# The residual update's sum on GpSimd instead of VectorE

### Which function is being tuned?

```python
def rms_norm(t, g):
    tf = t.astype(jnp.float32)
    y = tf * lax.rsqrt(jnp.mean(tf * tf, axis=-1, keepdims=True) + EPS)
    return (y * g.astype(jnp.float32)).astype(t.dtype)

for layer in range(DEPTH):
    ...
    h = h + gate1 * rms_norm(y, g_mix_post[layer])
    hn = rms_norm(h, g_ffn_pre[layer]) * (1 + scale2) + shift2
    y = conv_ffn(hn, ffn_w_up[layer], ffn_w_dw[layer], ffn_b_dw[layer], ffn_w_down[layer])
    h = h + gate2 * rms_norm(y, g_ffn_post[layer])
```

### What does the change do?

The addition of h leaves `dve_update` and becomes `pool_add` on GpSimd, with the same operands, the same waits and the same semaphore. In the output projection and in both feed-forward parts GpSimd runs all 32 of them at the end of its own work; in the Conformer stage addition i-2 follows the copy of tile i.

```diff
--- before.py
+++ after.py
@@ -1566,10 +1566,16 @@
                     dve.wait_ge(rs_o.h, rs_o.at(i - 1))
                 dve.scalar_tensor_tensor(out=self.tmp[i % 2][:], in0=self.y(i), scalar=self.small[i % 3][:, 2:3],
                                          in1=self.gg[:], op0=ALU.mult, op1=ALU.mult).then_inc(rs_t.h, 1)
-                dve.wait_ge(rs_h[i % 4].h, rs_h[i % 4].dma(i // 4 + 1))
-                dve.wait_ge(rs_t.h, rs_t.at(i + 1))
-                dve.tensor_tensor(out=self.hin[i % 4][:], in0=self.hin[i % 4][:], in1=self.tmp[i % 2][:], op=ALU.add
-                                  ).then_inc(rs_o.h, 1)
+
+            def pool_add(self, i):
+                pool.wait_ge(rs_h[i % 4].h, rs_h[i % 4].dma(i // 4 + 1))
+                pool.wait_ge(rs_t.h, rs_t.at(i + 1))
+                pool.tensor_tensor(out=self.hin[i % 4][:], in0=self.hin[i % 4][:], in1=self.tmp[i % 2][:], op=ALU.add
+                                   ).then_inc(rs_o.h, 1)
+
+            def pool_steps(self):
+                for i in range(32):
+                    self.pool_add(i)
 
             def dve_norm(self, i):
                 dve.wait_ge(nm_rs.h, nm_rs.at(i + 1))
@@ -1667,10 +1673,14 @@
                 def dve_op():
                     rs.dve_steps()
 
+                def pool_op():
+                    rs.pool_steps()
+
                 sp_op()
                 pe_op()
                 act_op()
                 dve_op()
+                pool_op()
                 rs.close()
                 barrier()
 
@@ -2155,6 +2166,10 @@
                         pool.tensor_copy(out=u4[i % 2][:].rearrange("p k (q m) -> p k q m", q=8),
                                          in_=u3T[i // 8 % 3][:, :, :, 16 * (i % 8):16 * (i % 8 + 1)]
                                          ).then_inc(cb_u4.h, 1)
+                        if i >= 2:
+                            rs.pool_add(i - 2)
+                    rs.pool_add(30)
+                    rs.pool_add(31)
 
                 def fetch(b):
```

### Where does the old version spend its time?

One profiled execution on the slowest core, in us unless ns is written; L12 is line 12 of the kernel. 1 busy time (PEld: TensorE's weight loads), 2 busy tenths in 40 slices (PEclk: granted clock), 3 DMA queues, 4 the chain that ended last, 5 costly groups with the idle time before them and its releaser, 6 DMA issues.

```text
span 4460.7 us, 64887 instructions; the slowest of 8 cores (4431.7 to 4460.7 us)
## 1 busy us (share of the span) xinstructions
PE 3613.4 (81%) x20021; PEld 1745.0 (39%) x20021; DVE 2748.0 (62%) x3636; ACT 2066.2 (46%) x3544; POOL 920.1 (21%) x1033
## 2 busy tenths in 40 slices
PE   4454498967529998699999999899208799999999
PEld 1101244422216663355555444344103355555444
DVE  3333685246536668788888644354449788888322
ACT  0134633135306667666666444334347666666211
POOL 1000000000150000144444200335122244444000
PEclk9998599959855559899999999899659899999999
DMA  5686413368763206555544465334676434424565
GB/s 73 121 204 168 109 17 52 87 205 276 245 188 90 63 2 189 147 91 95 93 84 69 126 179 170 89 106 126 199 212 185 133 73 78 77 59 83 138 179 144
DMA packets 469770, 560.33 MB, mean 126 GB/s; under 512 B 177296, under 2 KB 395224, under 8 KB 452121
## 3 DMA queue, kind: packets, MB, share of 16 engines
q1 hardware_dynamic: 272426, 462.85, 33.7%
q0 software_dynamic: 197008, 93.34, 16.2%
HBM read 426.57 MB, written 206.10 MB: 142 GB/s over the span
## 4 chain that ended last, share of the span: by engine, by line
PE 51%; DVE 20%; DMA 15%; issue 6%; ACT 4%; SPq 2%; POOL 2%; DVEq 1%; ACTq 0%; POOLq 0%
PE psall L1827 14%; PE psall L1804 14%; PE psall L1996 5%; DMA hbuf<-c_rs_h 3%; DVE f_g L1868 3%; DMA hbuf<-o_rs_h 3%; DVE f_u L1868 3%; DVE f_u L1871 3%; DVE f_g L1871 3%; PE psall L737 3%; DMA BdK<-f_stg 2%; DVE p_t L679 2%; PE psall L389 2%; POOL yS L1234 1%; PE psall L2008 1%
## 5 line engine op out<-in xcount | busy, mean ns | idle before, releaser
L1804 PE MATMUL psall<-hnT,f_wg 128*128 128x458 bf16 (+1 forms) x3168 | 678.9, 357 | 17.1 <-DMA f_wu<-ffn_w_up 17.1
L1804 PE MATMUL psall<-hnT,f_wu 128*128 128x458 bf16 (+1 forms) x3168 | 676.7, 356 | 0.0
L1790 POOL TENSOR_TENSOR f_stg<-f_g,f_u 128x456 bf16<-128x456 f32 (+1 forms) x396 | 456.1, 1152 | 703.6 <-DVE f_u L1871 684.9
L1827 PE MATMUL psall<-f_wd,f_a 128*128 128x512 bf16 x2560 | 575.1, 380 | 5.6 <-DVE f_u L1871 5.6
L1804 PEld LDWEIGHTS psall<-hnT,f_wg 128*128 128x128 bf16 x3168 | 305.6, 97 | 323.9 <-issue 25.8
L1804 PEld LDWEIGHTS psall<-hnT,f_wu 128*128 128x128 bf16 x3168 | 307.5, 97 | 305.5 <-issue 2.0
L1846 ACT ACTIVATE f_u<-psall,f_fb,f_fw 128x456 f32<-128x456 f32 (+1 forms) x396 | 288.6, 729 | 225.4 <-PE psall L1804 222.4
L1827 PEld LDWEIGHTS psall<-f_wd,f_a 128*128 128x128 bf16 x2560 | 249.6, 98 | 302.7 <-issue 8.7
L1852 ACT ACTIVATE f_g<-f_g 128x456 f32<-128x456 f32 (+1 forms) x396 | 230.7, 582 | 197.7 <-DVE f_g L1871 171.2
L1567 DVE SCALAR_TENSOR_TENSOR f_rs_t<-psall,f_rs_s,f_rs_gg 128x1024 f32<-128x1024 f32 x64 | 82.2, 1284 | 389.4 <-ACT f_rs_s L1535 389.4
L1846 ACT ACTIVATE f_g<-psall,f_fb,f_fw 128x456 f32<-128x456 f32 (+1 forms) x396 | 286.3, 723 | 57.5 <-PE psall L1804 40.1
(11 more groups left out here) (246 smaller groups left out, 6039.2 us busy)
## 6 DMA issues: line engine op xcount, KB each, us to landing
actT<-f_stg SPq DMA_DIRECT2D x40, 1024.0 KB, 4.1
f_a<-actT SPq DMA_DIRECT2D x32, 1280.0 KB, 8.5
f_rs_h<-hbuf SPq DMA_DIRECT2D x64, 512.0 KB, 4.4
m_w<-w_mod POOLq DMA_DIRECT2D x48, 512.0 KB, 7.3
f_dec<-c_decay SPq DMA_DIRECT2D x16, 1024.0 KB, 10.6
BdK<-f_stg SPq DMA_DIRECT2D x64, 256.0 KB, 2.5
pn_h<-x SPq DMA_DIRECT2D x32, 512.0 KB, 3.8
Bd<-h_stg SPq DMA_DIRECT2D x64, 256.0 KB, 2.7
```

What stands on the lines that cost most here:

```text
L1790: pool.tensor_tensor(out=stg[j % 2][:, s:s + n], in0=gu[i % 4][0][:, 0:n], in1=gu[i % 4][1][:, 0:n], op=ALU.mult).then_inc(fu_a.h, 1)
L1804: mm = pe.matmul(ps[m % NB][:, 0:n + 2], wgu[j % 3][half][:, kc, :], hnT[:, kc, s:s + n + 2], start=(kc == 0), stop=(kc == KC - 1))
L1827: mm = pe.matmul(rs.y(i)[:, hf * 512:(hf + 1) * 512], lt, wd[:, j, hf * 512:(hf + 1) * 512], start=(j == 0), stop=(j == NFF - 1))
```

### How fast was the old version?

| | |
|---|---|
| time, median of 3 | 4464.87 us (4462.34 to 4838.69) |
| the profiled execution: its own time | 4462.22 us |
| its span, slowest core | 4460.7 us |
| spans of the cores | 4431.7 to 4460.7 us |
| PE busy | 3613.4 us (81%) |
| DVE busy | 2748.0 us (62%) |
| ACT busy | 2066.2 us (46%) |
| POOL busy | 920.1 us (21%) |

### Faster or slower?

Change in run time: +0.87%.

The kernel after took 4503.80 us (the middle of three executions, 4503.78 to 4508.35) against 4464.87 us for the kernel before (4462.34 to 4471.85), a ratio of 1.0087 with a 95% interval of [1.0064, 1.011]. That is 38.9 us, and lies outside the predicted 4458 to 4490 us.

What follows compares the result with a forecast made beforehand. Stores on SyncE's queue were taken to bound the output projection and second convolution stage, TensorE the feed-forward stages. 4464.9 us plus 8.4 us for longer sums and about 1 us for GpSimd's duties gave about 4474; predicted 4473, range 4458 to 4490.

Steps and rivals of the forecast that it cites:

- The stores pace the two stages of the kernel before, VectorE does not.: Output projection and second convolution stage: SyncE's in-order store queue sets the pace, 28 store waits (132.5 us), two sum waits.
- the way to a faster kernel that the prediction held against itself: Two store-bound stages: VectorE really paces, 64 tiles save up to 1.2 us each, about 4396 us; no separate chance given.
- The 1.23 us per tile that VectorE loses lie off the path, and the change leaves the loop of stores alone.: All four stages: removing VectorE's 1.23 us sum per tile saves no time; the store loop, starts 5.74 us apart, stays unchanged.
- GpSimd needs about 2.6 us for the sum.: GpSimd's 1024-column sum, scaled from 1.15 us for 456 columns: about 2.6 us, below 5.7 even with its 1.11 us copy.
- The longer sum counts once at stage ends and starts, some 1.4 us each.: Four stage tails and the starts of the two store-bound stages: 6 x 1.4 = 8.4 us added.
- The feed-forward parts hide everything behind TensorE.: Both feed-forward stages: TensorE's 9.49 us for 44 matmuls of one tile lies far above any of the update's passes.
- About 1 us for GpSimd's duties around tile 8 of the Conformer.: Convolution stage, around tile 8: GpSimd's other duties add about 1 us to the total.

### Why was the prediction wrong?

The prediction said: about 4473 us, no change, since in the two stages that VectorE nearly fills (the output projection of layer 0 and the Conformer's loop over 32 tiles) the stores and not VectorE set the pace. The kernel took 4503.80 us against 4464.87 us before (the middle ones of three executions each; +38.9 us, 0.87%). The main cause is that GpSimd's sum and VectorE's passes with two SBUF inputs exclude each other. VectorE lost a pass of 1.23 us per tile and got about 1.8 us of waiting in its shift pass (the last of its passes on a tile: 3.05 instead of 1.23 us). Its cycle of four passes had been 5.25 us, and the sums of the output projection had started 5.32 us apart; with three passes and the wait the cycle is 5.87 us, and VectorE sets the pace. Two runs show it. When GpSimd merely added two constant tiles beside the unchanged kernel, in the output projection alone and with nobody waiting for the result, that stage went from 182.2 to 243.6 us. And when the sums stayed on GpSimd but the shift pass read one SBUF tile instead of two, the pass was back at 1.22 us and the two stages at 185.9 and 191.7 us, after 199.5 and 207.0 us.

Point by point:

- *The stores pace the two stages of the kernel before, VectorE does not.* Right in that a lighter VectorE saves nothing. SyncE's queue waited 28 times for a store to land and twice for a sum; and with VectorE's shift pass reduced to one input, VectorE had time to spare and those stages still took 185.9 and 191.7 us, no less than the 182.2 and 188.7 us of before. So the way to a faster kernel that the prediction held against itself, a VectorE that paces both stages (4396 us), was rightly given little. But VectorE was closer behind than the stores' rhythm of 5.74 us told. The sums of the first two thirds of the output projection came at VectorE's own 5.25 us, since four buffers of h let them run ahead of the stores.
- *The 1.23 us per tile that VectorE loses lie off the path, and the change leaves the loop of stores alone.* This is the step that failed. As a statement on the saving it was true, but it put at nothing, without a reason, what GpSimd's sum does to the three passes that stay on VectorE. At their durations of before these need about 3.8 us per tile. Measured, the three passes take 1.28 + 1.29 + 3.05 = 5.62 us, and the cycle 5.87 us. In the output projection the stores waited for the sum 21 times instead of twice. The margin was 5.32 - 5.25 = 0.07 us per tile, so a wait of 1.8 us that is offset by 1.2 us went straight through it. From the first sum of that stage to the last it is 179.7 instead of 164.5 us (means of 8 cores): 15.2 of the 17.3 us that the stage grew.
- *GpSimd needs about 2.6 us for the sum.* Fair for the work: 2.35 us where nothing is before it. But it takes 3.20 us in the output projection, where it waits behind VectorE's norm pass, the one before the shift pass. The price came from the feed-forward's first part, where GpSimd multiplies 456 columns in 1.15 us beside a VectorE that is busy nearly all the time. That row shows no sign of a collision, because the VectorE instructions there read one operand from PSUM and only one tile from SBUF.
- *The longer sum counts once at stage ends and starts, some 1.4 us each.* The size was about right: a sum announced 2.2 us late on each tile, through memsets that read nothing, lengthened its stage by 4.2 us. Where in a stage such a delay counts is shown only in part: 1.9 us of it lay behind the start of the last sum, 2.1 us between the first and the last.
- *The feed-forward parts hide everything behind TensorE.* Right: +2.0 and +0.6 us, though the norm's pass takes 3.06 instead of 1.28 us there.
- *About 1 us for GpSimd's duties around tile 8 of the Conformer.* Too small once VectorE sets the pace. GpSimd issues eight transfers there, for 7.01 us, and two sums start 11.21 us apart instead of 5.87: about 5 us. With the shift pass reduced to one input the whole loop of 32 tiles took only 3.0 us more than before. GpSimd's copy in that loop, 1.11 us before, collides too and takes 1.84 us after the change.

The trace of before held a hint. Its timeline, VectorE and GpSimd early in the Conformer's tile loop:

```profile
3352.09 1.62 POOL L2155 COPY c_u<-c_u3T 128x1024 bf16<-128x1024 bf16 x1 [4.10 <-PE psall L2183]
3352.91 1.87 DVE L1580 TENSOR_TENSOR c_rs_hn<-c_rs_t,c_rs_sh 128x1024 bf16<-128x1024 f32 x1
...
3355.98 1.04 POOL L2155 COPY c_u<-c_u3T 128x1024 bf16<-128x1024 bf16 x1 [2.27 <-PE psall L2183]
3356.27 1.82 DVE L1571 TENSOR_TENSOR c_rs_h<-c_rs_h,c_rs_t 128x1024 f32<-128x1024 f32 x1
...
3360.50 1.04 POOL L2155 COPY c_u<-c_u3T 128x1024 bf16<-128x1024 bf16 x1 [3.48 <-PE psall L2183]
3360.72 1.28 DVE L1567 SCALAR_TENSOR_TENSOR c_rs_t<-psall,c_rs_s,c_rs_gg 128x1024 f32<-128x1024 f32 x1
```

Twice a VectorE pass with two SBUF inputs starts within GpSimd's copy and takes 1.87 and 1.82 us instead of 1.23 us. The third time it is the gate's pass, which reads y from PSUM: copy and pass overlap, and both keep their time. On most later tiles the copy fell beside that pass, and nothing showed in the means.

A larger case stands in the Conformer's first half, which has no residual update. There VectorE adds up values and their squares (two SBUF inputs) while GpSimd multiplies series of 40 small tiles. Timeline of the kernel before:

```profile
2931.83 14.55 POOL L1979 TENSOR_TENSOR c_band<-c_w,c_mask 128x128 bf16<-128x128 f32 x40
...
2934.47 12.46 DVE L2059 TENSOR_TENSOR cf_S<-cf_S,c_u2s 128x512 f32<-128x512 f32 x1
```

A sum that takes 0.68 us otherwise took 12.46 us: it ended at 2946.93, less 0.68 us is 2946.25, when GpSimd's whole series was ending (2946.38). This also accounts for the 7.3 us that this half was longer in the profile after. Over the profiles of all six kernels, 8 cores each, it took 322 to 325 us on the cores without such a blocked sum, 326 to 331 us with one, 332 to 337 us with two, 338 to 341 us with three, and 342 to 346 us with four. The kernel before had 7 of them on its 8 cores, the kernel after 19, that is 1.5 more per core at about 5 us each. The kernels with the added constant tiles and with the memsets, whose Conformer is that of before, had 14 and 15.

One thing stays open: what decides how many sums of the Conformer's first half are caught, and so whether its 7.3 us belong to the change. The 2.2 us ahead of the output projection were not looked into.

### What carries over to other kernels?

Before moving a pass from VectorE to GpSimd, list what VectorE does meanwhile and from where its operands come. In this kernel a GpSimd instruction that reads SBUF stopped, for nearly its whole length, each VectorE instruction with two SBUF tiles as inputs that started within it, while passes with an operand in PSUM, or with a single SBUF tile, went on. So a move of 1.23 us bought VectorE 1.8 us of waiting. A stage whose pacing engine has another close behind is not safe from what happens to that other engine: note the margin as well as the leader. And take the margin over the whole stage, since buffers can let the follower run ahead for most of it: here 0.07 us per tile, where the rhythm of the stores suggested 0.4.

### What did the hardware show unexpectedly?

- An instruction that waits for the ports shows as busy, not as idle. The shift pass "took" 3.18 us, and its row has only 3.7 us of idle time before all 32 of them. VectorE's busy time rose from 2748.0 to 2777.4 us though 128 passes of 1.23 us (157 us) had left it; 11.4 us of the rise stand in the Conformer's first half. What gives it away is the same instruction with two durations: 1225 and 3185 ns.
- Who starts first wins by as little as 0.10 us: VectorE's sum at 1750.94 kept its 1.23 us, GpSimd's at 1751.04 took 3.34 us.
- A blocked VectorE sum did not get in between GpSimd's instructions when these followed one another without a gap: it waited 11.8 us, to the end of a series of 40 (14.55 us). In other series the sums got through at 0.9 us or less, and the series took 18.1 us; what decides between the two is open.
- A pass of VectorE that copies one SBUF tile with an accumulator output ran in 1.22 us inside a GpSimd sum, and a pass with two SBUF tiles in 1.23 us beside a GpSimd memset. The Trainium skill (SBUF — State Buffer, "Who interferes with whom") says so of instructions with at most one SBUF input outside the two-port modes, and of GpSimd instructions that only write; the traces agree with both.
